# A transformer layer with neighbourhood attention on eight cores: the front rebuilt, and the mixer input taken from a channels-by-tokens copy from block 5 on

### Which function is being tuned?

```python
def rms_norm(x, g):
    xf = x.astype(jnp.float32)
    y = xf * lax.rsqrt(jnp.mean(xf * xf, axis=-1, keepdims=True) + RMS_EPS)
    return (y * g.astype(jnp.float32)).astype(x.dtype)
...
def mixer(xn, w_in, b_gate, rpb, conv_w, w_attn_branch, w_conv_branch, w_out):
    proj = jnp.einsum('bld,de->ble', xn, w_in)
    splits = np.cumsum([D_ATTN, D_ATTN, D_ATTN, D_CONV, D_CONV, D_CONV])
    q, k, v, u, bg, cg, gl = jnp.split(proj, splits, axis=-1)
    a = neighbourhood_attention(q, k, v, rpb)                           # (B, L, D_ATTN)
    c = bg * short_conv(cg * u, conv_w)                                 # (B, L, D_CONV)
    gates = jax.nn.sigmoid(gl + b_gate)                                 # (B, L, 2*D_MODEL)
    g_a, g_c = jnp.split(gates, 2, axis=-1)
    merged = g_a * jnp.einsum('ble,ed->bld', a, w_attn_branch) + g_c * jnp.einsum('ble,ed->bld', c, w_conv_branch)
    return jnp.einsum('bld,de->ble', merged, w_out)


def swiglu(xn, w_ffn_in, w_ffn_down):
    h = jnp.einsum('bld,df->blf', xn, w_ffn_in)
    gate, up = jnp.split(h, 2, axis=-1)
    return jnp.einsum('blf,fd->bld', jax.nn.silu(gate) * up, w_ffn_down)
...
    for i in range(DEPTH):
        x = x + mixer(rms_norm(x, norm_mix_g[i]), w_in[i], b_gate[i], rpb[i], conv_w[i],
                      w_attn_branch[i], w_conv_branch[i], w_out[i])
        x = x + swiglu(rms_norm(x, norm_ffn_g[i]), w_ffn_in[i], w_ffn_down[i])
    return rms_norm(x, norm_final_g)
```

### Which lines change?

It has two parts. From block 5 on (`XT0`), the host also hands in x as channels by tokens (`xT`). The row tiles are still loaded and their squares summed, but the factor of each token is written to DRAM (`s_r`), read back to all partitions (`r_all`), and VectorE multiplies the loaded channels-by-tokens copy by gain and factor straight into `xnT` (`xtscale`); the scale per row tile, the transposes and the copies go. In the front, the weights come in laid out in groups, so that each group is one cast whose pieces are 1 KB in bf16; the first five groups are cast into the ring itself and stored to DRAM from there; casts are put ahead without pacing; all fourteen early row tiles have a buffer of their own; early tiles are copied out of PSUM by ScalarE; and in blocks 1 and 2 the product with v of an attention chunk comes two chunks after its scores. The norm of block 4 is placed anew.

```diff
+XT0 = 5
+
...
-        self.use = self.loaded = self.cast = 0
-        self.cap = 1
+        self.use = self.cast = 0
+        self.loaded = NSLOT
...
     def wnext(self, expect, keep=0):
-        early = (4, 5, 6, 8, 8, 11, 11, 12, 12, 13)
         u = self.use
-        self.cast_upto(early[u] if u < len(early) else 14 + (u - len(early)) * 3 // 4)
         assert self.wseq[u] == expect, (self.wseq[u], expect)
-        while self.loaded < min(u - keep + NSLOT, len(self.wseq), self.cap):
+        while self.loaded < min(u - keep + NSLOT, len(self.wseq)):
             li = self.loaded
-            self.cast_upto(self.first_use.index(self.wseq[li]) + 1)
+            if li == NSLOT:
+                for k in range(NSLOT):
+                    self.put("wstore", k, self.wseq[k])
             self.put("wload", li, self.wseq[li])
             self.loaded += 1
         self.use += 1
...
-        done, ns, nx, post = 0.0, 0, 0, None
+        done, ns, nx, posts = 0.0, 0, 0, []
         for w, f in units + [(0, None)]:
             last = f is None
...
             while ns < len(sides) and (last or at[ns] <= done + 1e-9):
-                if post is not None:
-                    post()
+                while len(posts) >= behind:
+                    posts.pop(0)()
                 pre, post = sides[ns]
                 pre()
+                posts.append(post if post is not None else lambda: None)
                 ns += 1
...
-        if post is not None:
+        for post in posts:
             post()
...
         self.put("xin", b, i, q, self.xin_free)
 
     def pre_norm(self, b, i, lag=2):
-        self.norm_tile("m", b, i, lag)
+        if b < XT0:
+            self.norm_tile("m", b, i, lag)
+            return
+        self.square("m", b, i)
+        v = self.at["norm", "m", b, i]
+        self.xin_free = ("sumsq", v + 1)
+        self.norm_scaled[v] = ("xt", 8 * (b - XT0 + 1))
+        self.later(lag, lambda: self.put("rsave", b, i, v))
+
+    def xt_load(self, b):
+        self.put("xtload", b, self.xin_free)
+        self.xin_free = ("xt", 8 * (b - XT0 + 1))
+
+    def xt_extras(self, b):
+        return [(0.05, lambda: self.xt_load(b))] if XT0 <= b < self.NBT else []
+
+    def xt_scales(self, b):
+        return [((lambda c=c: self.put("xtscale", b, c)), None) for c in range(8)]
...
-                if m == 0 and i > 0:
+                if m == behind - 1 and i > 0:
...
     def trs(self, b):
+        if XT0 <= b < self.NBT:
+            return self.xt_scales(b)
         return [((lambda i=i: self.pre_tr(b, i)), None) for i in self.pre_tiles(b)]
...
     def build(self):
         NB, NBT = self.NB, self.NBT
-        self.cast_upto(4)
+        self.cast_upto(NSLOT + 2)
         self.put("memsets")
         self.put("eload", 0)
+        self.put("ident")
...
-        for n in range(2, 5):
+        for n in range(1, len(EARLY)):
             self.put("eload", n)
+        self.put("consts", ("rbias", "bg16", "cw", "cm", "cvt", "gmt"))
         kv = self.kv_units((0, 1, 2))
         for n in range(len(EARLY) + 2):
             if n < len(EARLY):
                 self.square("e", *EARLY[n])
+                self.cast_upto(NSLOT + 2 * (n + 2))
             if 1 <= n <= len(EARLY):
                 self.scale("e", *EARLY[n - 1])
-                if n - 1 + 5 < len(EARLY):
-                    self.put("eload", n - 1 + 5)
             if 2 <= n < NE + 2:
                 self.pre_tr(*EARLY[n - 2])
             if n >= 8:
...
-        self.cap = len(self.wseq)
+        self.cast_upto(len(self.first_use))
+        self.put("clearq")
         for h in range(NH):
             self.put("hload", h)
-        self.put("consts")
-        hx = [(0.05 + 0.1 * h, lambda h=h: self.put("head", h)) for h in range(NH)]
-        hx.append((0.85, lambda: self.put("constw")))
-        for i in range(4):
-            hx.append((0.9, lambda i=i: self.load_xw(1, i)))
+        self.put("consts", ("gffn", "gfin"))
+        hx = [(0.3 + 0.085 * h, lambda h=h: self.put("head", h)) for h in range(NH)]
+        hx.append((0.95, lambda: self.put("constw")))
         self.weave(kv + self.q_units(1), [], extras=hx)
-        self.weave(self.z_units((0, 1, 2)), self.attn_chunks(1), extras=self.conv_behind_z(1))
+        self.weave(self.z_units((0, 1, 2)), self.attn_chunks(1, behind=2), extras=self.conv_behind_z(1), behind=2)
         self.weave(self.q_units(2), self.trs(3))
-        self.weave(self.kv_units((3,)), self.attn_chunks(2, (0, 1)))
-        self.weave(self.z_units((3,)), self.attn_chunks(2, (2, 3)))
-        self.weave(self.bg_units(1) + self.merge_units(1), [], extras=self.pre_slow(4, 0))
+        self.weave(self.kv_units((3,)), self.attn_chunks(2, (0, 1), behind=2), behind=2)
+        self.weave(self.z_units((3,)), self.attn_chunks(2, (2, 3), behind=2), behind=2)
+        self.weave(self.bg_units(1) + self.merge_units(1), [],
+                   extras=self.slow_load(0.02, 4, 0) + self.slow_norm(0.5, 4, 0) + self.slow_load(0.72, 4, 1))
         self.put("move")
         self.guest = False
         self.weave(self.wout_units(1), [],
-                   extras=self.conv_extras(2) + [(0.3 + 0.23 * i, lambda i=i: self.put("spill", i)) for i in range(4)])
+                   extras=self.conv_extras(2) + self.slow_norm(0.3, 4, 1) + [(0.3 + 0.23 * i, lambda i=i: self.put("spill", i)) for i in range(4)])
         for i in range(4):
             self.load_xw(2, i)
         for b in range(2, NB + 1):
             nt = b + 2
             if b < NB:
-                self.weave(self.bg_units(b) + self.merge_units(b), [], extras=self.pre_slow(4, 2) if b == 2 else ())
-                self.weave(self.q_units(b + 1) + self.wout_units(b), self.trs(nt))
+                self.weave(self.bg_units(b) + self.merge_units(b), [], extras=self.xt_extras(b + 2) if b > 2 else (
+                    self.slow_load(0.02, 4, 2) + self.slow_norm(0.5, 4, 2) + self.slow_load(0.72, 4, 3)))
+                self.weave(self.q_units(b + 1) + self.wout_units(b), self.trs(nt), lead=0.2 if b == 2 else 0.05, until=1.0 if b == 2 else 0.7,
+                           extras=self.slow_norm(0.0, 4, 3) if b == 2 else ())
                 self.weave(self.kv_units((nt,)) + self.z_units((nt,)), [self.norm2_tr(b, i) for i in range(4)],
                            lead=0.35 if b == 2 else 0.25)
...
+        early_rows = [xin[:, :]] + [t.rearrange("p a b -> p (a b)").bitcast(F32) for t in (mx[:, 0:4, :],)] + [
+            xw[:, i, :] for i in range(4)] + [t.rearrange("p a b -> p (a b)").bitcast(F32) for t in (
+                mx[:, 4:8, :], aT[:, :, :], cT[:, :, :], zT[0][:, :, :], zT[1][:, :, :], zT[2][:, :, :],
+                qT[:, 0:2, :, :].rearrange("p a b c -> p a (b c)"), qT[:, 2:4, :, :].rearrange("p a b c -> p a (b c)"))]
+        stage_after = [None, 1, 6, 7, 8, 9, 10, 11]
+
+
+        xt_lo = hT[:, :, :].rearrange("p a b -> p (a b)").bitcast(F32).rearrange("p (c t) -> p c t", c=6)
+        xt_hi = xin[:, :].rearrange("p (c t) -> p c t", c=2)
+        r_all = gmix[:, 0:512]
...
+        first_groups = order.wseq[:NSLOT]
+
+        def by_act(kind, b, i):
+
+            return kind == "m" and (b, i) in EARLY[:NE]
...
+        def xt_tokens(b):
+            return 256 if b == NBT - 1 else 512
...
                     li, g = a
                     src = weight_src(g)
-                    sp.wait_ge(cast_in[g], 16 * n_casts(g))
-                    if li >= NSLOT:
-                        how, n = order.group_done[li - NSLOT]
-                        if how == "half":
-                            sp.wait_ge(half_done, n)
-                        else:
-                            sp.wait_ge(*full(n))
+                    if g in first_groups:
+                        sp.wait_ge(stored[first_groups.index(g)], 16)
+                    else:
+                        sp.wait_ge(cast_in[g], 16)
+                    if li < 2 * NSLOT:
+                        sp.wait_ge(stored[li - NSLOT], 16)
+                    how, n = order.group_done[li - NSLOT]
+                    if how == "half":
+                        sp.wait_ge(half_done, n)
+                    else:
+                        sp.wait_ge(*full(n))
                     handle.dma_start(out=ring[li % NSLOT][:, 0:src.shape[1]], in_=src).then_inc(ring_in[li % NSLOT], 16)
+                elif name == "wstore":
+                    k, g = a
+                    sp.wait_ge(cast_in[g], 16)
+                    handle.dma_start(out=weight_src(g), in_=ring[k][:, :]).then_inc(stored[k], 16)
...
                     n = a[0]
-                    if n >= 5:
-                        sp.wait_ge(scaled, at["scaled", "e", *EARLY[n - 5]])
-                    handle.dma_start(out=early_rows[n % 5], in_=x_d[tok(*EARLY[n]), :]).then_inc(
-                        xin_in if n % 5 == 0 else xw_in[n % 5 - 1], 16)
+                    handle.dma_start(out=early_rows[n], in_=x_d[tok(*EARLY[n]), :]).then_inc(early_in[n], 16)
...
```

(137 more changed lines are left out.)

69 lines of the change are left out of this document (33 added, 36 removed).

### What does the profiler show before the change?

How to read it: one execution, slowest core, us unless ns; L and a number is a source line. 1 busy time by engine, 2 the same in 40 slices (tenths; PEclk the granted TensorE clock), 3 DMA queues, 4 the chain that set the end, 5 groups by cost and what they waited for, 6 DMA issues and landing times.

```text
span 4805.3 us, 74157 instructions; the slowest of 8 cores (4793.5 to 4805.3 us)
## 1 busy us (share of the span) xinstructions
PE 4638.0 (97%) x26296; PEld 2277.1 (47%) x26296; DVE 2267.9 (47%) x3613; ACT 1364.2 (28%) x2113; POOL 552.0 (11%) x904
## 2 busy tenths in 40 slices
PE   4788999999999999999999999999999999999998
PEld 2343445454444445454545454545444444445443
DVE  4343545454545444444545454545454544445443
ACT  2322323232232323223222232322223222222211
POOL 2001010101111010101010101010101101010200
PEclk8999999999999999999999999999999999999999
DMA  9969954545545454545454545454554545445543
GB/s 205 158 142 212 196 195 146 189 155 176 175 160 171 162 182 158 170 168 181 151 186 148 191 138 188 150 192 149 183 164 170 173 158 181 157 163 172 186 159 128
DMA packets 181668, 815.34 MB, mean 170 GB/s; under 512 B 16320, under 2 KB 63040, under 8 KB 117184
## 3 DMA queue, kind: packets, MB, share of 16 engines
q1 hardware_dynamic: 102528, 664.31, 41.0%
q0 software_dynamic: 78784, 146.29, 13.6%
HBM read 797.43 MB, written 76.02 MB: 182 GB/s over the span
## 4 chain that ended last, share of the span: by engine, by line
PE 92%; DMA 3%; issue 1%; DVE 1%; ACT 1%; SPq 1%; another core or an unknown queue 1%; POOL 0%; DVEq 0%; ACTq 0%; POOLq 0%
PE ps L888 69%; PE ps L986 15%; PE ps L1003 3%; PE ps L1018 2%; PE ps L921 2%; DMA sb_ring<-s_win 1%; DMA sb_xin<-x 1%; DMA sb_xw<-x 1%; SPq L800 0%; ACT sb_pexp L1106 0%; DVE sb_pT L1270 0%; DMA y<-sb_xw 0%; DMA s_x<-sb_xw 0%; DMA sb_ring<-s_wout 0%
## 5 line engine op out<-in xcount | busy, mean ns | idle before, releaser
L888 PE MATMUL ps<-sb_mx,sb_ring 128*128 128x512 bf16 x6688 | 1495.4, 379 | 0.3 <-DVE sb_hT L1246 0.3
L888 PE MATMUL ps<-sb_xnT,sb_ring 128*128 128x512 bf16 (+1 forms) x6112 | 1370.3, 379 | 27.7 <-ACT sb_tmp L1089 21.0
L888 PEld LDWEIGHTS ps<-sb_mx,sb_ring 128*128 128x128 bf16 x6688 | 651.4, 98 | 722.9 <-issue 1.1
L888 PEld LDWEIGHTS ps<-sb_xnT,sb_ring 128*128 128x128 bf16 x6112 | 592.3, 98 | 731.3 <-issue 56.5
L986 PE MATMUL ps<-sb_ring,sb_hT 128*128 128x512 bf16 x3520 | 787.9, 379 | 0.0
L1099 ACT ACTIVATE sb_tmp<-ps 128x512 f32<-128x512 f32 x440 | 262.6, 597 | 948.6 <-PE ps L888 948.3
L986 PEld LDWEIGHTS ps<-sb_ring,sb_hT 128*128 128x128 bf16 x3520 | 340.7, 98 | 381.6 <-issue 1.4
L1240 DVE SCALAR_TENSOR_TENSOR sb_tmp<-sb_tmp,ps 128x512 f32<-128x512 f32 x440 | 302.5, 688 | 458.9 <-ACT sb_tmp L1099 458.3
L1217 DVE SCALAR_TENSOR_TENSOR sb_tmp<-sb_tmp,ps 128x512 f32<-128x512 f32 x320 | 219.6, 687 | 585.0 <-PE ps L888 556.3
L850 POOL TENSOR_SCALAR sb_st<-sb_st 128x1 f32<-128x1 f32 x244 | 54.6, 224 | 3419.7 <-ACT sb_xntm L1052 2629.0
L1089 ACT ACTIVATE sb_tmp<-ps,sb_bg 128x512 f32<-128x512 f32 x320 | 219.5, 687 | 664.8 <-PE ps L888 601.5
(11 more groups left out here) (98 smaller groups left out, 3079.8 us busy)
## 6 DMA issues: line engine op xcount, KB each, us to landing
sb_ring<-s_wfi SPq DMA_DIRECT2D x220, 1024.0 KB, 5.7
sb_ring<-s_win SPq DMA_DIRECT2D x200, 1024.0 KB, 7.6
sb_ring<-s_wfd SPq DMA_DIRECT2D x80, 768.0 KB, 4.3
sb_ring<-s_wfd SPq DMA_DIRECT2D x80, 640.0 KB, 4.0
sb_ring<-s_wbr SPq DMA_DIRECT2D x40, 1024.0 KB, 5.4
sb_ring<-s_wout SPq DMA_DIRECT2D x40, 1024.0 KB, 11.0
y<-sb_xw POOLq DMA_DIRECT2D x76, 512.0 KB, 6.7
sb_xw<-x POOLq DMA_DIRECT2D x72, 512.0 KB, 8.8
```

Source lines behind the costliest of these rows:

```text
L888: ins = handle.matmul(out_ap, l, m, start=(start and k == 0), stop=(stop and k == n - 1), skip_group_check=not (start and stop))
```

### How long did it take before?

| | us |
|---|---|
| time, median of 3 | 4804.43 (4801.79 to 4807.7) |
| profiled execution | 4806.97 |
| span of its slowest core | 4805.3 |
| TensorE busy | 4638.0 (97%) |
| VectorE busy | 2267.9 (47%) |
| ScalarE busy | 1364.2 (28%) |
| GpSimd busy | 552.0 (11%) |
| DMA traffic | 815.34 MB, mean 170 GB/s |

### Faster or slower?

The edit cost 3.8% of the run time.

The change made the kernel slower. It took 4979.31 and 4997.98 us, where 4714 us (4660 to 4770) had been predicted; the ratio to the kernel before is 1.0381, with a 95% interval from 1.0346 to 1.0417. Executions in which one die ran at a lower clock (two of this kernel, at 5247.67 and 5344.68 us) are left out of every time in this document, and where the profiled execution was such a one, cores of the other die are read.

The account below looks back on a forecast made before the run. It took TensorE alone to bound the kernel after the first 400 us, and the front to be bound otherwise, by a chain with a weight load; 4804 - 40 (transposes) - 50 (front) = 4714 us, range 4660 to 4770 us.

Parts of the forecast that it names:

- 40 for the transposes: Blocks from 5 on: 528 mixer-input transposes at 76 ns each leave TensorE, 40 us less, all on the path.
- 50 for the front: Front: 30 us from an earlier projection start, a dozen from exponential chunks, under ten from later waits; 0 to 100 possible.
- the sum for the blocks: Blocks from 5 on: transposes go; eight vector multiplies and 2 MB more to load per block, neither expected to be waited for.
- near 65 in place of 95.8 us: Front: estimated start of the projections after the change, against the start read from the profile; worth 30 us.
- The strongest way to the other side: Unpaced casts delay front loads, 70 us; 2 MB copies delay ring loads, 4 us a block; 4840 us; slower by over 0.2%: 0.04.
- VectorE's multiplies: Blocks from 5 on: eight per block, fewer than the scales and evictions that go, on a half-busy engine; not waited for.
- delay ring loads by 4 us a block: Part of the slower case: 2 MB copies, in one queue with the weights, delay a ring load in each of 17 blocks.

### Why was the prediction wrong?

It forecast 4714 us as 4804 less 40 for the transposes and 50 for the front; the kernel took 4979 to 4998 us.

**The main cause: writing the factors.** The step that failed is the sum for the blocks: in place of the transposes it counted only eight vector multiplies and 2 MB of loads per block, and expected neither to be waited for. It left out the third thing that the change adds: four DMAs per block that write 128 factors of 4 bytes side by side into DRAM. This missing term was worth more than all that the prediction had on its list. Behind one such write the 16 DMA engines were full for 13 us at 12 GB/s: the write's own packets were over at once, and one of the next packets that each engine took up hung for up to 14 us, whichever queue it came from. With the writes taken out, and a gain vector read in place of the factors, the ratio to the kernel before fell from 1.0381 to 1.0086, about 140 us (4857.0 us); with the same number of 4-byte pieces put 512 bytes apart it was the same (4855.0 us), and with the side-by-side writes kept and only the source of the read-back changed the loss stayed (5039.8 us). So what costs is pieces written side by side; why the next packets hang behind them, no run shows. Within a block it acts like this: weight loads queue up, and the stores of y land in 15.8 in place of 6.7 us. GpSimd, which waits for them before it loads the next rows, starts the sums of the mixer input late. ScalarE waits for these sums before it can take up the gates (200.9 us in place of 56.2 between 880 and 4600 us), and TensorE waits for ScalarE, 117.0 us in 15 waits; the granted clock then averages 0.83 over 15 us behind one such wait. Not all of the 15.8 us is the writes': without them the stores still took 12.0 us, beside the 2 MB copy. But TensorE's wait fell to 24.2 us then. The reading that fits, not tested by itself, is that most of the longer landing goes by before TensorE has to wait, and only the last part is paid. The wait goes back to a store of y through an engine that is busy for 12% of the span, and nothing of this was to be read from busy shares.

The Trainium skill, "DMA: Bandwidth & Descriptors", section "Specifications", says that below 512 bytes a DMA engine reads, modifies and writes. The traces agree that such pieces can be dear, but not that size alone decides: 4-byte pieces 512 bytes apart landed in 3.9 us, and the kernel with them lost nothing to them.

**The front: the sign was wrong, by the order of the casts.** The prediction said that loading fourteen tiles at once, casting without pacing and letting the attention products lag would start the projections near 65 in place of 95.8 us and give 50 us in all. Both ends of that were off. Before the change the first projection matmuls ran at 48.7 us and a long row of them at 56.0 us; at 95.8 us they only went on after a wait for weights. In the changed kernel the first ones did run at 68 us, but the first long row at 124.3 us, so that the near hit of 65 us is luck. With the front rebuilt and no block using the copy the kernel took 4853.2 us, 0.8% or about 39 us more than the kernel before. GpSimd issues the casts and also takes the power for each row tile, in one order. After fifteen casts, issued in 22 us, it stood still before fifteen of the eighteen that followed, 5 to 27 us at a time and 163 us in all up to 210 us, and the powers stood behind those casts: the rows were in SBUF and squared, and their factors came last at about 209 us. With the casts moved behind the powers the last tile was scaled at 48 us and the kernel gained about 50 us. The strongest way to the other side named the unpaced casts, but had them delay the loads of tiles and weights; what they delayed was the engine that issues them. Its sum was off as well: 70 us in the front and 4 us in each of 17 blocks, less 40, make 4902 and not 4840 us, and the measured time lies above both.

**The transposes: right in kind, hidden in the time.** TensorE's transposes fell from 81.9 to 39.0 us between 880 and 4600 us, as forecast. With the factor writes gone, the blocks without any gate wait took 1.5 to 1.8 us less than the same blocks before (226.5 in place of 228.3 us), where 2.4 us per block had been forecast. Even then little of it reached the end: on the four cores read a gate wait of 13 to 28 us stayed between 900 and 4500 us. VectorE's multiplies were no price, as forecast, though they are not fewer than what goes: eight per block, of 0.9 us each, for four scales of 1.3 and four copies of 0.7 us.

**The 2 MB copy.** The way to the other side also had it delay ring loads by 4 us a block. Moved 20 us later, it made the kernel slower (5062.2 us, ratio 1.0539). With the writes gone and the casts moved as well, the late copy left 13 to 50 us of gate wait, by core, though the stores of y then landed in 7.6 us (median on core 4). What makes the rest of the wait, and why the cores then end between 4732 and 4801 us, stays open. That cores disturb each other's memory traffic would fit, but no run tested it.

With the casts moved, the copy late and no factor writes at all the kernel took 4818.8 us, ratio 1.0002. So without its two faults, and with the late copy, the change only breaks even in the slowest core, though the front is then 55 us ahead. The same with the copy at its first place was not run.

### What carries over to other kernels?

Put every DMA that a change adds into the sum, the smallest ones first: look at the size of a piece and at how close the pieces lie in DRAM, not at the bytes. Before pacing is taken away, see which engine issues the transfers and what else stands in its order: here, with fifteen casts issued, the issuing engine stood still, and so did everything behind them. And read an engine that is hardly busy by what waits for it; GpSimd at 12% held TensorE through one wait per block.

### What did the runs show of the hardware that was not expected?

- Behind one DMA from SBUF to DRAM of 128 pieces of 4 bytes, side by side in 512 bytes, all 16 DMA engines were full for about 13 us, in which 0.17 MB moved. With 512 bytes from piece to piece it landed in 3.9 us, and nothing behind it hung.
- The write's own 32 packets were over at once (2.4% of one us of the 16 engines). Of the packets taken up next one on each engine hung, for up to 14 us: 4 KB ones of a load of x from the same queue, and behind another such write 8 KB ones of a weight load from the other queue. A 768 KB weight load issued meanwhile took 19.8 us, where such loads took 4.3 us (median) before the change. The Trainium skill, "DMA: Bandwidth & Descriptors", section "SWDGE vs HWDGE vs iDMA", says that each DMA engine takes turns between its queues; here no packet of the other queue started from 1972.9 to 1986 us, while those at hand hung.
- GpSimd issued fifteen casts of 1 MB within 22 us; the next three came at 27, 46 and 56 us, and in between it did no more than take one tile's power, at 47 us.
